# Rounding the standard tiles' weights on ScalarE instead of GpSimd

### What does this kernel compute?

```python
def hybrid_layer(x, w_in, norm_gain, lb, hgrn_gain, rel_bias, w_out, cos, sin):
    h = rmsnorm(x, norm_gain)
    proj = jnp.einsum('bsd,de->bse', h, w_in)
    aq, af, ai, ag, bq, bk, bv, bg, cq, ck, cv, cg = split_columns(proj)
    ya = hgrn2_group(aq, af, ai, lb, hgrn_gain).astype(x.dtype) * jax.nn.silu(ag)
    yb = band_attention_group(bq, bk, bv, rel_bias).astype(x.dtype) * jax.nn.silu(bg)
    yc = retention_group(cq, ck, cv, cos, sin).astype(x.dtype) * jax.nn.silu(cg)
    y = jnp.concatenate([ya, yb, yc], axis=-1)
    return x + jnp.einsum('bse,ed->bsd', y, w_out)

def reference(...):
    ...
    return rmsnorm(x, final_gain)
```

### What does the change do?

For the granules of the standard tiles ScalarE makes `w_hi`, with an activation that copies; GpSimd waits for it and only subtracts. For the eight granules of the output projection that follow, GpSimd still does both. `high_until(slot)` rounds all granules up to three ahead of the one that TensorE is at in that position; it is called at the start of every `evict_until` and in five kinds of places more.

```diff
--- before.py
+++ after.py
@@ -761,8 +761,9 @@
 
             for n in range(IN_GRANULES, W0 + 2 * OPEN):
                 q, done = wslot(n), n - IN_GRANULES
-                pool.wait_ge(w_in[q], 16 * (done // NG + 1))
-                nc.gpsimd.tensor_scalar(w_hi[q][:], w_sum[q][:], 1.0, None, ALU.mult).then_inc(w_hi_done, 1)
+                if n >= W0:
+                    pool.wait_ge(w_in[q], 16 * (done // NG + 1))
+                    nc.gpsimd.tensor_scalar(w_hi[q][:], w_sum[q][:], 1.0, None, ALU.mult).then_inc(w_hi_done, 1)
                 pool.wait_ge(w_hi_done, done + 1)
                 nc.gpsimd.tensor_tensor(w_lo[q][:], w_sum[q][:], w_hi[q][:].bitcast(F32),
                                         ALU.subtract).then_inc(w_split, 1)
@@ -1258,8 +1259,20 @@
 
             pe_slot = {"next": IN_TILES}
 
+            std_next = {"n": IN_GRANULES}
+
+            def high_until(slot):
+
+                while std_next["n"] < min(W0, IN_GRANULES + max(slot, 0) // 2 + NG):
+                    n = std_next["n"]
+                    std_next["n"] += 1
+                    q, done = wslot(n), n - IN_GRANULES
+                    act.wait_ge(w_in[q], 16 * (done // NG + 1))
+                    nc.scalar.activation(w_hi[q][:], w_sum[q][:], ACT.Copy).then_inc(w_hi_done, 1)
+
             def evict_until(slot):
 
+                high_until(slot)
                 while pe_slot["next"] < DIRECT and 2 * NG * (pe_slot["next"] - IN_TILES + 1) <= slot:
                     g = pe_slot["next"]
                     pe_slot["next"] += 1
@@ -1350,6 +1363,7 @@
             load_z(2, VT, z2_in)
             qe_exp_of(0)
             h_high(13)
+            high_until(-2)
 
 
             def a_unit(u):
@@ -1357,12 +1371,14 @@
                 if u > 0:
                     a_z_first(u)
                     a_z_second(u)
+                    high_until(b - 2)
                     sigmoid(2 * u, Q)
                     norm_first(0, A_M0 * u, 2 * u, u - 1)
                     kd_exp_of(u)
                     qe_exp_of(u)
                     lv_exp_of(u, 0)
                     norm_second(u)
+                    high_until(b + 2)
                     norm_ln(1, A_M1 * u, 16 * u)
                     norm_exp(1, A_M1 * u)
                     evict_until(b + 4)
@@ -1430,6 +1446,7 @@
             load_bias(0)
             b_high(0)
             norm_second(A_HEADS)
+            high_until(A_FROM + A_EACH * A_HEADS + 2)
             norm_ln(1, M1_B, 16 * A_HEADS)
             norm_exp(1, M1_B)
             evict_until(A_FROM + A_EACH * A_HEADS + 4)
@@ -1559,11 +1576,14 @@
                 c_unit(i)
 
             i, m = C_HEADS - 1, 2 * A_HEADS + B_HEADS + C_HEADS - 1
+            high_until(220)
             act.wait_ge(y_stored, 16 * UNITS)
             for n in range(3):
                 load_y(n)
+            high_until(223)
             copy_v(M0_C + C_M0 * i + 1)
             load_y(3)
+            high_until(2 * NG * STD)
             for n in range(4):
                 first_hi(n)
             for n in range(4, HK):
```

### Where does the old version spend its time?

The page is one execution under the profiler, slowest core; times in us unless marked ns, Lnnn a source line. Parts: engine busy times, 40 slices in busy tenths (PEclk is TensorE's granted clock), DMA queues, the critical chain, the costliest instruction groups (busy, mean ns, idle before and its releaser), DMA issues.

```text
span 1784.1 us, 26920 instructions
## 1 busy us (share of the span) xinstructions
PE 1744.6 (98%) x10330; PEld 1440.9 (81%) x10330; DVE 1218.6 (68%) x1714; ACT 669.6 (38%) x972; POOL 778.8 (44%) x545
## 2 busy tenths in 40 slices
PE   7999999999999999999999999999999999999996
PEld 6888888888888777888888888888888877888874
DVE  7856666554678988887787356555655548777987
ACT  4423334333435244353343233333533223333442
POOL 4545444444455744444444333333333450355450
PEclk9999999999999999999999999999999999999998
DMA  7767777685987424333234332323433269678876
GB/s 254 231 226 256 242 233 263 218 270 181 304 264 249 160 78 125 90 87 121 88 84 125 103 108 95 107 88 92 149 105 119 88 223 361 219 241 262 286 232 223
DMA packets 160851, 323.29 MB, mean 181 GB/s; under 512 B 18378, under 2 KB 19151, under 8 KB 160724
## 3 DMA queue, kind: packets, MB, share of 16 engines
q1 hardware_dynamic: 146458, 276.52, 48.7%
q10 hardware_dynamic: 14266, 45.05, 7.3%
HBM read 275.35 MB, written 46.15 MB: 180 GB/s over the span
## 4 chain that ended last, share of the span: by engine, by line
PE 91%; DVE 5%; DMA 1%; issue 1%; ACT 1%; POOL 0%; SPq 0%; ACTq 0%; DVEq 0%; POOLq 0%
PE prj L813 34%; PE prj L792 31%; PE prj L1095 14%; PE mix L958 2%; PE mix L941 2%; PE mix L832 1%; PE mix L951 1%; DVE arena L2279 1%; PE mix L884 1%; DMA in_raw<-in_wi 1%; PE mix L911 1%; PE mix L914 1%; PE mix L900 1%; PE mix L989 1%; PE mix L1011 1%
## 5 line engine op out<-in xcount | busy, mean ns | idle before, releaser
L765 POOL TENSOR_SCALAR w_hi<-w_sum 128x512 fp32r<-128x512 f32 x124 | 201.9, 1629 | 498.9 <-DMA w_sum<-in_w 481.1
L792 PE MATMUL prj<-in_hi,w_hi 128*128 128x512 f32 x840 | 329.3, 392 | 10.0 <-DVE w_lo L1687 9.6
L792 PE MATMUL prj<-in_lo,w_hi 128*128 128x512 f32 x840 | 327.8, 390 | 0.0
L792 PE MATMUL prj<-in_hi,w_lo 128*128 128x512 f32 x840 | 327.8, 390 | 0.0
L813 PE MATMUL prj<-mv_hi,w_hi 128*128 128x512 f32 x928 | 300.3, 405 | 0.9 <-DVE mv_lo L1756 0.9
L752 POOL TENSOR_TENSOR w_sum<-in_raw,in_raw 128x512 f32<-128x512 f32 x150 | 200.2, 1335 | 212.6 <-PE prj L792 201.8
L813 PE MATMUL prj<-mv_lo,w_hi 128*128 128x512 f32 x928 | 288.1, 392 | 0.0
L813 PE MATMUL prj<-mv_hi,w_lo 128*128 128x512 f32 x928 | 286.3, 390 | 0.0
L813 PEld LDWEIGHTS prj<-mv_hi,w_lo 128*128 128x128 f32 x928 | 174.2, 188 | 38.7
L813 PEld LDWEIGHTS prj<-mv_lo,w_hi 128*128 128x128 f32 x928 | 174.1, 188 | 38.4
L792 PEld LDWEIGHTS prj<-in_hi,w_hi 128*128 128x128 f32 x840 | 158.2, 188 | 45.1 <-issue 10.1
(11 more groups left out here) (177 smaller groups left out, 2480.3 us busy)
## 6 DMA issues: line engine op xcount, KB each, us to landing
in_raw<-in_wi SPq DMA_DIRECT2D x360, 256.0 KB, 3.2
raws<-in_wo SPq DMA_DIRECT2D x184, 256.0 KB, 3.5
w_sum<-in_w SPq DMA_DIRECT2D x116, 256.0 KB, 3.0
arena<-z_scratch ACTq DMA_DIRECT2D x56, 512.0 KB, 3.9
y_in<-y_scratch SPq DMA_DIRECT2D x80, 256.0 KB, 4.6
z_scratch<-acc_in SPq DMA_DIRECT2D x60, 256.0 KB, 3.7
z_scratch<-stage SPq DMA_DIRECT2D x26, 512.0 KB, 4.2
x_even<-in_xT SPq DMA_DIRECT2D x44, 256.0 KB, 3.9
```

Source lines behind the costliest of these rows:

```text
L765: nc.gpsimd.tensor_scalar(w_hi[q][:], w_sum[q][:], 1.0, None, ALU.mult).then_inc(w_hi_done, 1)
L792: last = nc.tensor.matmul(out, wt[wslot(n)][:, i % GRAN, :], mv[j % 2][:, i, :], start=(i == 0 and wt is w_hi and mv is in_hi), stop=(i == ...
```

### What were the times without the change?

| | |
|---|---|
| median of 3 runs | 1789.12 us (1784.25 to 1790.57) |
| profiled execution | 1785.92 us, span 1784.1 us |
| PE busy | 1744.6 us (98%) |
| DVE busy | 1218.6 us (68%) |
| ACT busy | 669.6 us (38%) |
| POOL busy | 778.8 us (44%) |
| first and last start of GpSimd's 124 roundings (L765) | 582.4 and 1467.1 us |
| granted TensorE clock, mean | 0.995 |

### What was expected?

The prediction took TensorE's own matmuls, left unchanged, as the bound. Its terms summed to 0, perhaps 1 us saved in VectorE's chains and 1 us lost in small waits, giving 1788.5 us, range 1783 to 1796.

### What happened to the run time?

The kernel now needs 0.89% more time.

The kernel became slower: 1801.15 us median (1799.29 to 1803.05), against 1786.76 us for the kernel before in the same comparison, four runs of each. The ratio is 1.0089, with a 95% interval of 1.0072 to 1.0106, which is 16 us (13 to 19); the two medians lie 14.4 us apart, and the two profiled spans 14.2. The forecast was no change, 1788.5 us with a range up to 1796.

A forecast was written before the change was run, and what follows sets the result against it.

The forecast's parts named there:

- slack taken from the steady state: Standard tiles' weights: load, rounding and subtraction take 6.0 us before, about 5.1 after, far inside three granules, over 20 us.
- ScalarE's delay to the heads: Attention units: a 0.63 us copy fits ScalarE's 3.6 us idle gap before an exponential; elsewhere 0.6 us delays are taken up.
- The copies' size: ScalarE's 116 added copies: 0.63 us each, about 73 us more on top of 670 us busy time.
- GpSimd's relief: About 189 us less GpSimd busy time shortens nothing TensorE waits for; perhaps 1 us saved in VectorE's chains.
- The named way to the other side: ScalarE's added waits: TensorE loses about 0.5 us in some 25 places, about 1801 us; slower by over 0.5% 0.11.
- Its other form: Same slower case: ScalarE reaches some added waits before the load has landed; priced within the about 1801 us.

### Why was the prediction wrong?

**Main cause of the outcome.** The kernel lost 16 us by the ratio (14.4 between the medians), and most of it because ScalarE reached the first four weight granules of the standard tiles too late. (The standard tiles are the last 29 tiles of the input projection; a granule is a quarter of a tile's weights.) Its copy of the first one started at 595.44 us, where GpSimd had started at 582.44. TensorE was through with the stage before at about 588 us, stood for 10.7 us, and then ran 3.5 us at about half speed, 1.7 us more than at full. With only these four copies on ScalarE the kernel took 1796.94 us (10.4 us above before); with these four on GpSimd and the other 112 on ScalarE it took 1789.9 (4.6 above); with all 116 on ScalarE, but the first three copies put in front of one exponential, 1790.72 (4.1 above). The 4 to 5 us that are left fit an estimate of 4.6: four later waits of TensorE for a weight, 6.5 us together, and a half-speed stretch behind the longest of them, 1.7, less 3.6 us of small waits of before that are gone.

**The step that failed: slack taken from the steady state.** The prediction held that load, rounding and subtraction take 5 to 6 us and lie far inside the three granules, over 20 us, by which the loads run ahead of TensorE, and so put the cost of a late copy at nothing. That is a fact of the middle of the stage, read from an attention head's part of it. At the entry, the first matmul of the standard tiles, nothing runs ahead: the first load is issued at about 579 us, the matmul wants the granule at 587, and GpSimd had it ready 1 us ahead. The slack there was 1 us, not 20. The trace of before held the sum. There ScalarE waits 7.06 us for VectorE before an exponential at 592.72 us, and the operations up to the place of the first call last until about 596.9. A copy (0.6) and a subtraction (1.3) behind that end at about 598.8, 12 us after the matmul's start at 586.76. The wait measured was 10.7. Behind the entry the slack failed four times more: 3.1 us in the first head, and 3.4 us in three places near the end of the stage.

**ScalarE's delay to the heads: right as far as shown.** The prediction let a copy of 0.63 us vanish in the gaps in front of exponentials in the attention units, and expected its load to have landed. With 82 copies in the middle of the stage, those of the first four of the five attention units among them, the kernel took 1785.2 us against 1785.81 (ratio 0.9985 to 1.0003), and no wait of TensorE for ScalarE grew by more than 0.3 us. Six of these copies did stand for their load, 14.4 us together, without a loss in that time. The copies' size was right too, 0.617 us at the median. The Trainium skill, page "VectorE: DVE Perf Modes", section "The TRN2 errata", gives 224 cycles and one more per element at 1.2 GHz for ScalarE between SBUF operands, by which 512 elements take an estimated 613 ns; the trace agrees, with 617.

**GpSimd's relief brings nothing: right for the sum, not for its parts.** The kernel with the 82 copies is not measurably faster than before. But it has a new wait of 3.1 us and a half-speed stretch behind it, and 3.6 us of waits for ScalarE and VectorE are gone; the prediction had about 1 us saved and 1 us lost. That GpSimd's relief took these waits away is not shown.

**The named way to the other side: right time, wrong shape.** It was "late enough that a weight is missing", with 1801 us and a chance of 0.11 for slower by over 0.5%; measured were 1801.15. That the two numbers agree is luck, as it was priced as 0.5 us in some 25 places. It was one wait of 10.7 us and four of 6.5 us together, the two longest behind a longer wait of ScalarE for something else: VectorE at the entry, TensorE's transposes in the first head. Two of them (1.5 and 1.4 us) lie in the retention units, where the calls are far apart, from 1299 to 1314 us without a copy; with the last 28 granules on GpSimd they were gone. Its other form, that ScalarE reaches a copy before the load has landed, came true seven times, and none of these stood before the four largest of the five waits. A fixed order has a few long waits in it, and those could have been looked up one by one.

### What carries over to other kernels?

When an operation moves to another in-order engine, its new start can be set by what stands ahead of it in that engine's order, and here it was, not by its length or that engine's load. Look up the first and the last use and every gap between the calls: read from the trace where the receiving engine would be at that point, and compare with when the consumer needs the result. A prefetch distance read in the middle of a stage need not hold at its entry: here it was over 20 us in the middle and 1 us at the entry. A kernel that takes as long as before can hide a new wait behind old ones that are gone, so compare the waits and not the time alone.

### What was not expected of the hardware?

GpSimd's subtraction of one 128x512 granule took 1.26 us at the least and 3.77 at the most in the kernel after, and the one at 611.07 us before took 5.05. Both long ones ran beside a row of VectorE operations, and VectorE's 128x512 operations took 0.68 us in some places and 1.8 in others. It can be that the two slow each other down; no run took it apart. With the roundings gone from GpSimd, VectorE's busy time fell by only 15.6 us, and it did not fall everywhere: the mean of one group of 128x512 operations went from 1138 to 842 ns, that of another from 827 to 1057.
